# First mixer's attention with the value product turned around: values held, probabilities moving, outputs feature-major

**Trace summary.** How to read it: one execution, slowest core, us unless ns; L and a number is a source line. 1 busy time by engine, 2 the same in 40 slices (tenths; PEclk the granted TensorE clock), 3 DMA queues, 4 the chain that set the end, 5 groups by cost and what they waited for, 6 DMA issues and landing times.

```text
span 1191.3 us, 23500 instructions
## 1 busy us (share of the span) xinstructions
PE 1152.2 (97%) x9992; PEld 1074.7 (90%) x9992; DVE 757.7 (64%) x1292; ACT 603.0 (51%) x1029; POOL 31.9 (3%) x46
## 2 busy tenths in 40 slices
PE   7999989999999999999999999999999999999997
PEld 6999878999988988888789998889999998999986
DVE  5675756676736668756667675475754676667644
ACT  4566655444434673434345444364458745454533
POOL 0000000000000010330000000000000000000000
PEclk9999999999999999999899999999999999999999
DMA  9843225876554533001378765536653444676651
GB/s 270 259 124 107 72 72 146 223 193 195 196 190 145 178 107 106 3 4 39 112 208 229 201 189 199 189 113 209 191 180 125 143 142 132 188 202 187 204 185 71
DMA packets 218916, 185.38 MB, mean 156 GB/s; under 512 B 11266, under 2 KB 204048, under 8 KB 218684
## 3 DMA queue, kind: packets, MB, share of 16 engines
q1 hardware_dynamic: 217226, 181.50, 50.9%
q0 software_dynamic: 384, 1.05, 0.4%
q10 hardware_dynamic: 1202, 1.34, 0.3%
HBM read 181.77 MB, written 1.05 MB: 153 GB/s over the span
## 4 chain that ended last, share of the span: by engine, by line
PE 86%; DVE 7%; ACT 4%; DMA 1%; issue 1%; SPq 0%; DVEq 0%; ACTq 0%
PE bank L849 24%; PE bank L851 23%; PE bank L850 23%; DVE w_lo L2277 2%; PE bank L1441 1%; ACT w_hi L1764 1%; PE bank L836 1%; PE bank L1211 1%; PE bank L1222 1%; DMA ring<-in_w_ffn_in 1%; PE bank L1417 1%; PE bank L1425 1%; DVE act_pair L2259 1%; PE bank L1033 1%; PE bank L1329 1%
## 5 line engine op out<-in xcount | busy, mean ns | idle before, releaser
L2277 DVE TENSOR_TENSOR w_lo<-ring,w_hi 128x1024 fp32r<-128x1024 f32 (+2 forms) x332 | 380.2, 1187 | 235.5 <-ACT w_hi L1764 234.7
L1764 ACT ACTIVATE w_hi<-ring 128x1024 fp32r<-128x1024 f32 (+2 forms) x330 | 322.2, 1027 | 387.0 <-PE bank L851 372.4
L849 PE MATMUL bank<-act_pair,w_hi 128*128 128x256 f32 (+1 forms) x1499 | 419.1, 280 | 7.7 <-issue 3.4
L850 PE MATMUL bank<-act_pair,w_hi 128*128 128x256 f32 (+1 forms) x1499 | 415.5, 277 | 0.0
L851 PE MATMUL bank<-act_pair,w_lo 128*128 128x256 f32 (+1 forms) x1499 | 415.4, 277 | 0.0
L849 PEld LDWEIGHTS bank<-act_pair,w_hi 128*128 128x128 f32 (+1 forms) x1499 | 280.9, 187 | 11.3 <-issue 6.8
L850 PEld LDWEIGHTS bank<-act_pair,w_hi 128*128 128x128 f32 (+1 forms) x1499 | 281.0, 187 | 0.2
L851 PEld LDWEIGHTS bank<-act_pair,w_lo 128*128 128x128 f32 (+1 forms) x1499 | 281.0, 187 | 0.2
L849 PE MATMUL bank<-w_hi,act_pair 128*128 128x256 f32 (+1 forms) x436 | 134.7, 309 | 4.7 <-DVE act_pair L2257 1.3
L851 PE MATMUL bank<-w_hi,act_pair 128*128 128x256 f32 (+1 forms) x436 | 132.9, 305 | 0.0
L850 PE MATMUL bank<-w_lo,act_pair 128*128 128x256 f32 (+1 forms) x436 | 132.8, 305 | 0.0
(11 more groups left out here) (333 smaller groups left out, 1291.3 us busy)
## 6 DMA issues: line engine op xcount, KB each, us to landing
ring<-in_w_ffn_in SPq DMA_DIRECT2D x88, 512.0 KB, 5.2
ring<-in_w_in SPq DMA_DIRECT2D x28, 1024.0 KB, 5.2
ring<-in_w_ffn_out SPq DMA_DIRECT2D x22, 1024.0 KB, 4.8
ring<-in_rw_w_in SPq DMA_DIRECT2D x11, 1024.0 KB, 5.3
ring<-in_w_gate SPq DMA_DIRECT2D x22, 512.0 KB, 4.0
ring<-in_w_up SPq DMA_DIRECT2D x22, 512.0 KB, 5.3
ring<-in_w_down SPq DMA_DIRECT2D x11, 1024.0 KB, 4.9
ring<-in_w_o SPq DMA_DIRECT2D x8, 1024.0 KB, 4.8
```

The costliest lines, as they stand in the source:

```text
L849: pe.matmul(o, ahl[0], bhl[0], start=first, stop=False)
L850: pe.matmul(o, ahl[0], bhl[1], start=False, stop=False)
L1764: ins = act.activation(tiles[0], raw, copy)
L2277: ins = dve.tensor_tensor(tiles[1], raw, tiles[0], ALU.subtract)
```

**Starting point.**

| | value |
|---|---|
| median of three runs | 1195.71 us (1194.1 to 1197.28) |
| span of the profiled execution | 1191.3 us |
| TensorE busy | 1152.2 us, 97% |
| VectorE busy | 757.7 us, 64% |
| ScalarE busy | 603.0 us, 51% |
| share of the chain that ended last | PE 86%, DVE 7%, ACT 4% |
| granted TensorE clock, mean | 0.993 |

**Task.**

```python
def chunk(c0):
    ...
    p_c = _masked_softmax(s_c, dist_c >= 0)
    o_c = jnp.einsum('bgrqn,bngd->bqgrd', p_c, vc_b)
    ...
    p_s = _masked_softmax(s_s, mask_s[:, :, None])
    o_s = jnp.einsum('bgrqk,bgqkd->bqgrd', p_s, vg)
    ...
    p_w = _masked_softmax(s_w, mask_w)
    o_w = jnp.einsum('bgrqk,bkgd->bqgrd', p_w, vwc)
    return gc[:, :, 0] * o_c + gc[:, :, 1] * o_s + gc[:, :, 2] * o_w
...
def _mem_attention(q_mem, mem_n, w_kv):
    ...
    p = jax.nn.softmax(s, axis=-1)
    return jnp.einsum('bhsm,bmhd->bshd', p, v).reshape(B, S, MEM_WIDTH)
...
cross = _mem_attention(q_mem, mn, w_mem_kv[i])
x = x + jnp.concatenate([mix, cross], axis=-1) @ w_o[i]
```

**Modification.** The probabilities are multiplied by gate over sum on VectorE while they are still token-major (`pair_scale`), ahead of their transposes; `pair_exp` now ticks for each head of a pair. In `pair_values` the values are the held operand and the turned probabilities move, so that the output comes feature-major, the two heads of a pair on output partitions 0 to 63 and 64 to 127 of one bank; `compressed_values` is turned in the same way. The sums of the branches are kept in `mix0`, feature-major, and split into high and low parts during the last steps; `to_fm` and its evacuation are gone. The rows of `w_o` are loaded in the order of the pairs. The first two row units of the output projection stand around the last pair's transposes. Fills, bank assignments and the evacuations after them are re-ordered, and the loop has 14 rounds where it had 15. The diff, cut to its core:

```diff
+                b = at[n] if isinstance(at, tuple) else at + n
+                uses[name].append((b, fills[b]))
+                fills[b] += 1
...
+    def slot_head_rows(w, j):
+
+        def loads(dst):
+            d = dst.rearrange("p (k n) -> p k n", k=2)
+            for a in range(2):
+                for p in range(2):
+                    h = head_of(p, 2 * j + a)
+                    yield (d[p * DH:(p + 1) * DH, a, :], w[h * DH:(h + 1) * DH, :])
+        return loads
...
+    for name, b in (("cs0", 1), ("cs1", 2), ("kmem0", 0), ("pct0", 1), ("pct1", 2), ("vmem0", 0), ("oc0", 1), ("oc1", 2),
+                    ("oc2", 1), ("oc3", 2), ("kmem1", 0), ("vmem1", 2)):
+        unit(name, 1, proj.get(name), at=b)
+    FILLS = [[("kc", 0), ("kc", 1)], [("vc", 0), ("vc", 1)], [("q2", 0), ("q2", 1)], [("kw", 0), ("kw", 1)], [("vw", 0), ("vw", 1)],
+             [("qm0", 0), ("qm0", 1)], [("kmem0", 0)], [("kmem0", 1)], [("vmem0", 0)], [("vmem0", 1)], [("kmem1", 0)], [("kmem1", 1)],
+             [("vmem1", 0)], [("vmem1", 1)]]
+    DONE_BEFORE = ["gl", "kc", "vc", "q2", "kw", "vw", "qm0", None, "kmem0", None, "vmem0", None, "kmem1", None, "vmem1"]
...
-        unit(f"wo0_{j}", 4 if j == 0 else 0, slot_rows(T["w_o"][0], j))
+        unit(f"wo0_{j}", 4 if j == 0 else 0, (slot_head_rows if j < 3 else slot_rows)(T["w_o"][0], j), at=(4, 5, 0, 1))
...
-    pair_o_bank = bank[3][:, 0:4 * DH].rearrange("p (h q d) -> p h q d", h=2, q=QT)
+    pair_o_bank = bank[3][:, 0:S]
+    mix0 = rows_tm[:, 0:NT * S].rearrange("p (i t) -> p i t", i=NT)
+    FM_BANKS = {"nsa": (4, 5, 6, 7), "wo0": (2, 3, 6, 7), "lower": (0, 1, 2, 3)}
...
                 begin(f"oc{2 * qt}"), begin(f"oc{2 * qt + 1}")
                 pe.wait_ge(*evacuated(f"pct{qt}"))
                 for p in range(2):
-                    if p:
-                        pe.wait_ge(sem("lower_groups"), 2 * qt + 2)
-                    for r in range(R):
-                        for gp in range(2):
-                            rows = slice(32 * (2 * p + gp), 32 * (2 * p + gp) + NCMP)
-                            c = (p * R + r) * DH
-                            ins = pe.matmul(bank_of(f"oc{2 * qt + gp}")[:, c:c + DH], p_cmpT[rows, qt, r * P:(r + 1) * P],
-                                            vcb[rows, :], start=True, stop=True)
-                            if r == R - 1:
-                                ins.then_inc(unit_done if p else sem("lower_groups"), 1)
+                    for gp in range(2):
+                        rows = slice(32 * (2 * p + gp), 32 * (2 * p + gp) + NCMP)
+                        ins = pe.matmul(bank_of(f"oc{2 * qt + gp}")[p * DH:(p + 1) * DH, 0:R * P], vcb[rows, :],
+                                        p_cmpT[rows, qt, :], start=True, stop=True)
+                        if p:
+                            ins.then_inc(unit_done, 1)
...
+                pe.wait_ge(*((sem("pair_exp"), 2 * s) if PAIRS[s - 1][0] == "mem0" else (sem("pair_nmax"), s)))
...
         def pair_turn(s):
 
-            pe.wait_ge(sem("pair_exp"), s + 1)
             for p in range(2):
+                pe.wait_ge(sem("pair_scaled"), 2 * s + p + 1)
                 for qt, kt, c in pair_blocks(s):
                     ins = pe.transpose(bank[6 + p][:, c:c + P], sbuf_p[:, p * 512 + c:p * 512 + c + P], ident)
                 ins.then_inc(sem("pair_pt"), 1)
@@ -1432,26 +1440,28 @@
                 pe.wait_ge(*evacuated(name))
             if s:
                 pe.wait_ge(sem("pair_read"), s)
-            for p in range(2):
-                pe.wait_ge(sem("pair_copied"), 2 * s + p + 1)
-                _, _, v = pair_operands(s, p)
-                for qt in range(QT):
-                    mine = [(kt, c) for q, kt, c in pair_blocks(s) if q == qt]
-                    for m, (kt, c) in enumerate(mine):
-                        ins = pe.matmul(pair_o_bank[:, p, qt, :], sbuf_pt[:, p * 512 + c:p * 512 + c + P],
-                                        v[:, kt, :], start=(m == 0), stop=(m == len(mine) - 1))
+            pe.wait_ge(sem("pair_copied"), 2 * s + 2)
+            for kt in range(QT):
+                for p in range(2):
+                    _, _, v = pair_operands(s, p)
+                    turned = sbuf_pt[:, p * 512:(p + 1) * 512]
+                    o = pair_o_bank[p * DH:(p + 1) * DH, :]
+                    if PAIRS[s][0] == "mem0":
+                        moving = turned.rearrange("p (q k t) -> p k q t", q=QT, k=QT)[:, kt]
+                        o = o.rearrange("p (q t) -> p q t", q=QT)
+                    else:
+
+                        moving, o = (turned[:, 0:S], o) if kt == 0 else (turned[:, S:S + P], o[:, P:S])
+                    ins = pe.matmul(o, v[:, kt, :], moving, start=(kt == 0), stop=(kt == QT - 1))
             ins.then_inc(sem("pair_o"), 1)
...
-            for s in range(len(PAIRS) + 1):
-                if s < len(PAIRS):
-                    pair_scores(s)
+            for s in range(len(PAIRS)):
+                pair_scores(s)
+                if s == 0:
+                    turn_narrow("gl", 3 * H)
                 if s:
                     pair_turn(s - 1)
-                if s < 7 or s in (7, 9, 11):
-                    fill(s, 0)
+                fill(*FILLS[s][0])
                 if s:
                     pair_values(s - 1)
-                if s == 10:
-                    compressed_values((0,))
-                if s < 7 or s in (8, 10, 12):
-                    fill(s, 1)
+                for one in FILLS[s][1:]:
+                    fill(*one)
                 small_units(s)
+
+        def mix_row(j):
+
+            pe.wait_ge(*((sem("mix0_lo"), j + 1) if j < 3 else (sem("pair_read"), len(PAIRS))))
+            row_unit("wo0_", j, 4, fm_of["wo0"])
...
-        to_fm("pair_read", len(PAIRS))
-        fm_ready()
-        for j in range(4):
-            row_unit("wo0_", j, 4, fm_of["wo0"])
-        residual_to_fm(4, lambda i: evacuated("wo0_0", i))
+        pe.wait_ge(sem("pair_exp"), 2 * len(PAIRS))
+        mix_row(0)
+        pair_turn(len(PAIRS) - 1)
+        mix_row(1)
+        pair_values(len(PAIRS) - 1)
+        mix_row(2), mix_row(3)
+        residual_to_fm(FM_BANKS["wo0"], lambda i: evacuated("wo0_0", i))
         ffn("f0")
...
-            ins.then_inc(tick(own, "pair_exp"), 1)
+                ins.then_inc(tick(own, "pair_exp"), 1)
...
-            if s == 6:
+            if s == 7:
                 evac("kmem0", kmem0)
-            if s == 7:
                 act.wait_ge(sem("scmp_ready"), 1)
                 sall = s_cmp.rearrange("p q r a n -> p (q r a) n")[:, :, 0:NCMP]
                 act.activation(sall, sall, ACT.Exp).then_inc(tick(own, "ecmp_ready"), 1)
             if s == 8:
                 for qt in range(QT):
                     evac(f"pct{qt}", p_cmpT[:, qt, :], src=bank_of(f"pct{qt}")[:, 0:R * P])
-            if s == 10:
+            if s == 11:
                 evac("kmem1", kmem1)
+                act.wait_ge(*evacuated("oc3"))
+                act.wait_ge(sem("pair_read"), 10)
+                high_mix(0), high_mix(1)
+            if s == 12:
+                act.wait_ge(sem("pair_read"), NT * 2)
+                high_mix(2)
+            if s == 13:
+                high_memory(12)
+
+        def high_mix(j):
+
+            t = slice(2 * j, 2 * j + 2)
+            act.activation(fm_of["wo0"][0][:, t, :], mix0[:, t, :], copy).then_inc(tick(own, "mix0_hi"), 1)
+
+        def high_memory(s):
+
+            act.wait_ge(sem("pair_o"), s + 1)
+            act.activation(fm_of["wo0"][0][:, s - 6, :], pair_o_bank, copy).then_inc(tick(own, "mix0_hi"), 1)
...
-        for s in range(len(PAIRS) + 1):
+        act.wait_ge(*evacuated("glT"))
+        act.activation(gates, gates, ACT.Sigmoid).then_inc(tick(own, "gates_ready"), 1)
+        for s in range(len(PAIRS)):
             if s:
                 pair_copy(s - 1)
-            if s == len(PAIRS) and DONE_BEFORE[s - 1]:
-                ahead(DONE_BEFORE[s - 1])
-            if s < len(PAIRS):
-                if DONE_BEFORE[s] and s < len(PAIRS) - 1:
-                    ahead(DONE_BEFORE[s])
-                pair_exps(s)
+            pair_exps(s)
+            if DONE_BEFORE[s]:
+                ahead(DONE_BEFORE[s])
             step_end(s)
-        from_banks([(fm_of["wo0"], None)])
+        ahead("vmem1")
+        pair_copy(len(PAIRS) - 1)
+        ahead("wo0_0")
+        high_memory(len(PAIRS) - 1)
...
+        def pair_scale(s):
+
+            kind, i = PAIRS[s]
+            for p in range(2):
+                dve.wait_ge(sem("pair_exp"), 2 * s + p + 1)
+                dve.reciprocal(pair_coef[:, s, p], pair_sum[:, s, p]).then_inc(tick(own), 1)
+                dve.wait_ge(*last(own))
+                if kind != "mem0":
+                    gp, r = divmod(i, R)
+                    if s == 0 and p == 0:
+                        dve.wait_ge(sem("gates_ready"), 1)
```

(154 more changed lines are left out.)

31 lines of the change are left out of this document (11 added, 20 removed).

**Estimate beforehand.** The prediction took TensorE to bound the first mixer's attention, busy 108.2 of 113.4 us. Savings of 17.7 us less 7.5 charged for VectorE gave net about -10: 1185.5 us, range 1180.0 to 1193.5.

**Outcome.** About level: a run takes 0.28% less time than it did.

The changed kernel took 1192.06 us (median of 20 runs, 1187.06 to 1193.7) against 1194.54 us for the kernel before in 20 runs beside it. The ratio is 0.9972, with a 95% interval of 0.9964 to 0.998: about 3.3 us faster, where 9 to 10 were forecast.

The account below looks back on a forecast made before the run.

Parts of the forecast that it names:

- What the change removes: First mixer's attention: shorter pair products, shorter compressed outputs and a shorter tail save 17.7 us in sum.
- 8.4 us for the twelve pairs: Output products of the head pairs: 1.45 us each falls to an estimated 0.75, saving 8.4 us over twelve.
- 2 for the compressed outputs: Compressed outputs, 24 passes in 1.86 us per token tile: about 2 us saved in all.
- 7.3 for the tail: Last scores to first output-projection product: 12.3 us falls to about 5 with output rows between last steps, 7.3 saved.
- the two heads' column halves run side by side: Pair output products: column halves overlap as row halves do in the scores, about 0.14 us a pass there.
- 5 us stay ahead of the first output row: Tail: of 12.3 us from last scores to first output-projection product, about 5 stay.
- What comes back: Scaling between exponential and transpose loads VectorE and makes it wait for exponentials; 7.5 us charged against the savings.
- 7.5 us were charged for VectorE's loop: Attention loop: VectorE's turn of 6 to 7 us limits some late steps; 7.5 us charged, 12 in the adverse case.
- VectorE's added work: Scaling on VectorE: 1.2 us more per pair, 17 in all, making it busy 92 of about 100 us.
- VectorE as the limit on some late steps only: Eight late steps with half a fill, about 5 us of TensorE: VectorE's turn of 6 to 7 us limits some.

**Why the prediction was wrong.**

The change was forecast to gain 9 to 10 us and gained 3.3 (1192.06 against 1194.54 us, ratio 0.9972). The direction was right, and so was the mechanism of the shorter products; the balance of what goes and what comes back was not.

**The main cause.** In the loop of head pairs, from the first to the last pair's scores, the shorter products gained nothing. Start to start, an output product of a pair fell from 1.38 to 0.81 us (12 in the loop, 6.8 us) and the compressed outputs of a token tile from 1.79 to 0.80 (2.0 us): 8.8 us of TensorE's work left the loop. Like for like, that is with the half fill of 2.8 us counted in that the change moved behind the last scores, the loop still takes 113.0 us against 112.4, so 9.4 us came back. TensorE's idle time rose by 6.1 us, from 2.1 to 8.3, and all of its new waits are on VectorE; 1.7 us more went to a lower granted clock (3.4 us lost in the loop to stretches at 1.2 GHz, 1.7 before), and 1.6 us are spread too thinly to name. VectorE is late since the scaling by gate over sum was put between exponential and transpose. Each step now goes from VectorE's maxima to ScalarE's exponentials and back to VectorE's scaling before TensorE can transpose: VectorE stands behind the exponentials for 15.9 us in 13 waits, where it had none to speak of, ScalarE behind the maxima for 15.9 us, where it was 1.3, and VectorE is 9.5 us busier, so that maxima, weight splits and the compressed chain (VectorE's work on the compressed branch's probabilities) come late.

What of this is order and what is load was tested. With the scaling moved in the old kernel, together with the order of work that it brings, the time rose by a factor of 1.0069; without its multiplications it was 1.0084, although VectorE had 13 us less to do. So there the load costs nothing, and what costs is the order and the wait on the small operations, which these two runs do not separate. In the changed kernel the multiplications count: without them TensorE's idle time in the loop was 3.1 us less at the same clock, the loop 3.5 us shorter and the ratio 0.9955. The order alone is worth less there. With the weight splits ahead of the exponentials and the scaling, and the compressed chain one step later, the loop was 2.4 us and the tail 1.5 us shorter and the ratio 0.9935, with all the arithmetic in place; but only 0.7 us of the loop's 2.4 are idle time, and 1.7 are one stretch at 1.2 GHz less. Either of these two moves by itself left the loop at 110.8 and 110.2 us, because the wait that it took away came back elsewhere. So about half of the 6.1 us of new idle time is shown to hang on the multiplications. The rest stays open: with both moves TensorE still waits 5.0 us for the scaled probabilities, and no run had the turned products with transposes that do not wait for the scaling at all.

**What the change removes: right in kind, somewhat large.** The forecast was 8.4 us for the twelve pairs, 2 for the compressed outputs and 7.3 for the tail, 17.7 in all. They measured 6.8, 2.0 and 5.5, 14.3 in all. The pairs were sized from the recorded length of a product, 1.45 us, where 1.38 pass until the next one starts, and a turned one was estimated at 0.75 and takes 0.81. The step that the two heads' column halves run side by side was right: a memory pair's eight float32 passes of 256 columns take 1.02 us from start to start, 0.13 each, where such passes that hold all 128 columns take 0.23 each (twelve from 449.04 to 451.82 us in the kernel before). The Trainium skill, TensorEngine Tiling (Array Packing), Performance Considerations, names just this swap of held and moving operand with two column tiles for a moving dimension of 64; the trace agrees, with 0.81 us for what took 1.38. The same section warns that tiling speeds up TensorE but not the PSUM evacuation behind it. The trace agrees in small, with 1.1 us in which TensorE waited for an evacuation by VectorE; the larger waits were on the scaling and on the work that stood behind it.

**The tail: the whole of the gain.** Output rows laid around the last pair were to cover its exponential, scaling, copy and split. With them the stretch from the last scores to the residual's transposes is 28.65 us against 34.15, like for like. Of these 5.5 us, 3.8 are passes that are no longer there (16 transposes in 1.97 us, and two memory products of 16 passes that now have 8) and 1.7 are idle time. With the same rows behind the last pair this stretch was 5.0 us longer, 2.0 of idle time and 3.3 of lower clock, the kernel 2.0 us longer, and its ratio 0.9995. The forecast was that 5 us stay ahead of the first output row, which saves 7.3. That came true: 7.35 us pass from the last scores (156.56) to the first output product (163.91), and 4.6 without the half fill. But the last pair's transposes and its product, which used to be ahead of the first row, now stand behind it, so that 5.5 us are saved and not 7.3.

**What comes back: the step that failed.** 7.5 us were charged for VectorE's loop, against 10.4 removed there (8.4 and 2), so the loop was to gain 2.9 us. It lost 0.6: 9.4 us came back, against 8.8 removed. VectorE's added work was even estimated too high: 12.3 us over loop and tail (105.6 against 93.3), where 17 were forecast, so that it is luck that the charge was not further off. The step that failed is that this work was set beside TensorE's time as an average, with VectorE as the limit on some late steps only. In fact waits stand in early steps as well, as the 1.8 us for a weight split near 73 us of the execution, and VectorE's standing still counts as much as its work: 86.4 us busy and 15.9 behind the exponentials are 102 of 110 us. In such a loop work that is taken off TensorE mostly lengthens its waits. Of the 6.9 us between the forecast gain of 10.2 (from 1195.71 us) and the 3.3 measured, this step has 1.9, what the change removes has 3.4 (1.6 in the pairs, 1.8 in the tail), and 1.6 fell away outside this stage.

**The clock: not in the forecast.** In the profiled executions the last product of the stage, the attention with its output projection, came 5.2 us earlier, yet the kernel gained 3.3. Mean granted clock over the runs fell from 0.9891 to 0.9874, by estimate 0.8 to 2.0 us: 2.0 if every lost cycle made the kernel longer, 0.8 by how time and clock went together over the 21 runs of the kernel before. So the clock is a part of the difference, and how large a part stays open. The profiled executions show one place of it: in the second mixer, untouched by the change, the clock of the changed kernel was 0.53 between 447 and 458 us, and 1.00 in the kernel before. Just ahead of that fall TensorE had run twelve passes that hold 12 rows only (from 444.98 us), but the kernel before ran the same ones at 449.04 without a fall. The changed kernel and every variant built on it but the fastest lost 5.1 to 6.8 us to the clock between 380 and 480 us, while the fastest (splits first and compressed chain later), the kernel before and both variants of it lost 1.7. What sets this off was not isolated, and it is only seen in single executions. The Trainium skill, TensorE: Matmul & The Clock Gate, What's actually happening, says that in three kernels the gate was only ever at half or at full rate; the trace agrees in that the granted clock from 450 to 456 us reads 0.50.

**What to carry to other kernels.**

When products are shortened on the bounding engine by giving another engine work inside the same loop, write down that engine's queue for one step, with the waits in it, and not only its busy time: 86 us busy plus 16 us standing behind ScalarE left VectorE next to no slack in a loop of 110 us. A wait that vanishes in one place and stands in another, loop unchanged, is the mark of a late engine. Into the time in which it would stand still goes work that does not need the other engine: here the weight split was put there, but it needs ScalarE's half first, and of 15.9 us behind the exponentials 5.8 stayed and 7.1 behind ScalarE's splits took the place of 1.2. Before a re-ordering is credited with a gain, take the clock out of it: of 2.4 us here, 1.7 were a stretch of low clock less. The end of a serial loop, where nothing fills the waits, was the surest place to gain here: it gave 5.5 us, more than this change kept in all, and with its cover taken away the kernel was level with the one before.

**What the runs showed of the hardware.**

- The granted clock of one and the same kernel varies between executions, and its time with it by more than this change is worth: 0.985 to 0.995 over 21 runs of the kernel before, with times from 1192.38 to 1197.7 us.
- More waits came with more low clock. With the scaling alone in the old kernel 4.7 us more of idle time in the loop came with 6.8 us more lost to stretches at 1.2 GHz, in one execution.
- Two halves of the array's columns work side by side on float32. The first line is of the kernel before, passes of 256 columns that hold 128, 0.23 us each from start to start (the next product starts at 451.82); the second of the changed one, two heads on 64 held columns each, 0.13 us a pass (the next starts at 176.95):

```profile
449.04 2.85 PE L1516 MATMUL bank<-arena 12*128 12x256 f32 x12
```

```profile
175.93 1.08 PE L1455 MATMUL bank<-sbuf_pt,arena 128*64 128x256 f32 x8
```

- Half as many held columns load faster, in 137 ns instead of 192. The first line is of the kernel before, the second of the changed one (durations in ns, min/median/max):

```profile
L1441 PEld LDWEIGHTS bank<-arena,sbuf_pt x176: 186/192/193, 57.9 to 167.1; 128*128 128x128 f32 x176
```

```profile
L1455 PEld LDWEIGHTS bank<-sbuf_pt,arena x112: 132/137/137, 57.9 to 176.4; 128*64 128x64 f32 x112
```
